# Decoder layer on eight cores: weight loads of four units in rows of 16 KB instead of two in rows of 8 KB

## The edit

The table GROUPS says how many units each load brings, for every kind of weight. For z, o, w_out, w_ff1 and w_ff2 it is four: 2 MB in rows of 16 KB, into four neighbouring places that begin at a multiple of four. The weights lie in DRAM as one block for each load, so a block is contiguous. The loads of the weights before the gates keep their sizes. The row for w_ff2 lists fifteen groups of four and then 2, 1 and 1, which is 64 units; w_ff2 has 32 (KF = 4096 / 128), so its loads are the first eight groups, each of four units, and the last load of the kernel is one of 2 MB. SyncE now waits once for a reader that freed several of the places of a load.

```diff
@@ -108,28 +108,33 @@
 NRING = 7
 LAG = 1
 AHEAD = NRING - LAG
-NRAW, NLATE, NSINGLE = 24, 20, 2
+NRAW, NLATE = 24, 20
+
+WIDTH = {"xdv": S + DW, "kv": KVR, "qa": 2 * QL, "dk": DW, "uq": 2 * QL, "dq": 2 * DW, "ukv": NKVL * DW, "z": FB, "o": FB, "out": FB, "ff1": FB, "ff2": FB}
+GROUPS = {"xdv": [1] * 8, "kv": [2] * 4, "qa": [1] * 4, "dk": [2] * 4, "uq": [1] * 3, "dq": [1] * 4, "ukv": [1] * 2,
+          "z": [4] * 4, "o": [4] * 2, "out": [4] * 2, "ff1": [4] * 8, "ff2": [4] * 15 + [2, 1, 1]}
+LOAD_AT, UNITS_IN, BLOCK_AT = {}, {}, {}
+for _kind, _sizes in GROUPS.items():
+    _first = 0
+    for _g, _size in enumerate(_sizes):
+        UNITS_IN[_kind, _g], BLOCK_AT[_kind, _g] = _size, P * _first * WIDTH[_kind]
+        for _n in range(_size):
+            LOAD_AT[_kind, _first + _n] = (_kind, _g), _n * WIDTH[_kind]
+        _first += _size
 LOADS, SPLITS = [], []
-PAIRED = ("z", "o", "out", "ff1", "ff2")
 
 
 def load_at(unit):
 
     kind, n = unit
-    if kind == "ff2" and n >= KF - NSINGLE:
-        return ("last", n - (KF - NSINGLE)), 0
-    return ((kind, n // 2), n % 2 * FB) if kind in PAIRED else (unit, 0)
+    return LOAD_AT["xdv" if kind == "dv" else kind, n]
 
 
 for _u in UNITS:
+    if load_at(_u)[0] not in LOADS:
+        LOADS.append(load_at(_u)[0])
     if _u[0] == "dv":
-        LOADS.append(("xdv", _u[1]))
         SPLITS.append(("x", _u[1]))
-    elif _u[0] in ("kv", "dk"):
-        if _u[1] % 2 == 0:
-            LOADS.append((_u[0], _u[1] // 2))
-    elif load_at(_u)[0] not in LOADS:
-        LOADS.append(load_at(_u)[0])
     SPLITS += [i for i in ITEMS if i[:2] == _u]
 LN = {u: n for n, u in enumerate(LOADS)}
 SN = {u: n for n, u in enumerate(SPLITS)}
@@ -139,14 +144,11 @@
 def load_of(split):
 
     kind, n = split[:2]
-    if kind == "x":
-        return ("xdv", n), slice(0, S), False
-    if kind == "dv":
-        return ("xdv", n), slice(S, S + DW), True
-    if kind == "ukv":
-        return ("ukv", n), slice(split[2] * DW, (split[2] + 1) * DW), split[2] == NKVL - 1
-    w = {"kv": KVR, "dk": DW}[kind]
-    return (kind, n // 2), slice(n % 2 * w, (n % 2 + 1) * w), n % 2 == 1
+    load, first = LOAD_AT["xdv" if kind in ("x", "dv") else kind, n]
+    w = {"x": S, "dv": DW, "kv": KVR, "dk": DW, "ukv": DW}[kind]
+    first += {"x": 0, "dv": S, "kv": 0, "dk": 0, "ukv": split[-1] * DW}[kind]
+    last_unit = LOAD_AT.get((load[0], n + 1), (None, 0))[0] != load
+    return load, slice(first, first + w), last_unit and kind != "x" and (kind != "ukv" or split[2] == NKVL - 1)
 
 
 def place_of(tile):
@@ -187,10 +189,10 @@
         DONE_AT[load_of(SPLITS[_n])[0]] = _at, SPLITS[_n]
     elif _kind == "unit" and load_at(UNITS[_n])[0] in LN and UNITS[_n][0] not in ("kv", "dk", "ukv"):
         DONE_AT[load_at(UNITS[_n])[0]] = _at, UNITS[_n]
-SIZE = [2 if u[0] in PAIRED else 1 for u in LOADS]
+SIZE = [-(-UNITS_IN[u] * WIDTH[u[0]] // FB) for u in LOADS]
 SLOT, BEFORE = [], []
 for _n, _u in enumerate(LOADS):
-    _s = min(range(0, NRAW + NLATE, SIZE[_n]), key=lambda s: (max(FREE_AT[s:s + SIZE[_n]]), s))
+    _s = min(range(0, NRAW + NLATE, (1, 2, 4, 4)[SIZE[_n] - 1]), key=lambda s: (max(FREE_AT[s:s + SIZE[_n]]), s))
     _all = range(_s, _s + SIZE[_n])
     SLOT.append(_s)
     BEFORE.append([FREED_BY[s] for s in _all])
@@ -349,11 +351,8 @@
 
         def load(u):
 
-            kind, n = u
-            if kind == "last":
-                return a["w_ff2"][(KF - NSINGLE + n) // 2][:, n % 2 * FB:(n % 2 + 1) * FB]
-            packed = {"xdv": "xdv", "z": "w_gate"}
-            return a[packed.get(kind, "w_" + kind)][n]
+            w = UNITS_IN[u] * WIDTH[u[0]]
+            return a["w_" + u[0]][BLOCK_AT[u]:BLOCK_AT[u] + P * w].rearrange("(p n) -> p n", p=P)
 
         def own_tile(buf, tile):
 
@@ -365,7 +364,7 @@
             RAW_COUNT[u] = _count[SLOT[n]]
 
         def raw_place(u):
-            slot, width = SLOT[LN[u]], SIZE[LN[u]] * FB
+            slot, width = SLOT[LN[u]], UNITS_IN[u] * WIDTH[u[0]]
             for places, buf in ((range(NRAW), raw), (AFTER_X, late_x), (AFTER_RING, late_r), (AFTER_VALUES, late_v), (AFTER_LAST, late_k)):
                 if slot in places:
                     first = (slot - places.start) * FB
@@ -389,7 +388,9 @@
         @block.sync
         def _(sp):
             for n, u in enumerate(LOADS):
-                for freed_by, slot in zip(BEFORE[n], range(SLOT[n], SLOT[n] + SIZE[n])):
+                for m, (freed_by, slot) in enumerate(zip(BEFORE[n], range(SLOT[n], SLOT[n] + SIZE[n]))):
+                    if freed_by is not None and freed_by in BEFORE[n][:m]:
+                        continue
                     if freed_by in SN:
                         sp.wait_ge(w_low, SN[freed_by] + 1)
                         if freed_by[0] == "dv":
...
@@ -1228,9 +1230,18 @@
                     gain()
 
 
+def blocks(kind, units):
+
+    w, n = [], 0
+    for size in GROUPS[kind]:
+        w.append(units[n:n + size].transpose(1, 0, 2).ravel())
+        n += size
+    return np.concatenate(w)
+
+
 def by_parts(w, parts):
 
-    return np.ascontiguousarray(w.reshape(-1, parts, P, w.shape[1]).transpose(0, 2, 1, 3).reshape(-1, P, parts * w.shape[1]))
+    return w.reshape(-1, parts, P, w.shape[1]).transpose(0, 2, 1, 3).reshape(-1, P, parts * w.shape[1])
 
 
 def kernel(**inputs):
@@ -1241,22 +1252,23 @@
     shared = {}
 
     w_in = np.asarray(inputs["w_in"])[0]
-    shared["w_qa"], shared["w_kv"] = by_parts(w_in[:, 0:QL], 2), by_parts(w_in[:, QL:C_DQ], 2)
-    shared["w_dq"], shared["w_dk"] = by_parts(w_in[:, C_DQ:C_DQ + DW], 2), by_parts(w_in[:, C_DQ + DW:C_DV], 2)
+    w = {"qa": by_parts(w_in[:, 0:QL], 2), "kv": by_parts(w_in[:, QL:C_DQ], 1),
+         "dq": by_parts(w_in[:, C_DQ:C_DQ + DW], 2), "dk": by_parts(w_in[:, C_DQ + DW:C_DV], 1)}
     w_dv = by_parts(w_in[:, C_DV:C_GATE], 1)
-    shared["w_gate"] = np.concatenate([by_parts(w_in[:, C_GATE + b * D:C_GATE + (b + 1) * D], 2) for b in range(2)])
-    shared["w_o"] = np.concatenate([by_parts(np.asarray(inputs[name])[0], 2) for name in ("w_o_dil", "w_o_mla")])
-    shared["w_out"] = by_parts(np.asarray(inputs["w_out"])[0].reshape(KD, P, D)[BY_PLACE].reshape(D, D), 2)
-    shared["w_ff2"] = by_parts(np.asarray(inputs["w_ff2"])[0], 2)
+    w["z"] = np.concatenate([by_parts(w_in[:, C_GATE + b * D:C_GATE + (b + 1) * D], 1) for b in range(2)])
+    w["o"] = np.concatenate([by_parts(np.asarray(inputs[name])[0], 1) for name in ("w_o_dil", "w_o_mla")])
+    w["out"] = by_parts(np.asarray(inputs["w_out"])[0], 1)[BY_PLACE]
+    w["ff2"] = by_parts(np.asarray(inputs["w_ff2"])[0], 1)
     w_ff1 = np.asarray(inputs["w_ff1"])[0]
-    shared["w_ff1"] = np.concatenate([by_parts(w_ff1[:, b * FB:(b + 1) * FB], 2) for b in range(NFB)])
+    w["ff1"] = np.concatenate([by_parts(w_ff1[:, b * FB:(b + 1) * FB], 1) for b in range(NFB)])
     w_ukv = np.asarray(inputs["w_ukv"]).reshape(KVL, HEADS, NOPE + VD)
-    shared["w_ukv"] = np.concatenate([by_parts(w_ukv[..., :NOPE].reshape(KVL, DW), 2), by_parts(w_ukv[..., NOPE:].reshape(KVL, DW), 2)])
+    w["ukv"] = np.concatenate([by_parts(w_ukv[..., part].reshape(KVL, DW), 2) for part in (slice(0, NOPE), slice(NOPE, None))])
 
...
-    shared["w_uq"] = by_parts(np.concatenate([w_uq[..., :NOPE].reshape(QL, 2, 2 * P), w_uq_rope.reshape(QL, 2, P)], axis=2).reshape(QL, 2 * QL), 1)
+    w["uq"] = by_parts(np.concatenate([w_uq[..., :NOPE].reshape(QL, 2, 2 * P), w_uq_rope.reshape(QL, 2, P)], axis=2).reshape(QL, 2 * QL), 1)
+    shared.update({f"w_{kind}": blocks(kind, units) for kind, units in w.items()})
...
```

More of the change, by code:

```diff
@@ L413, in _ @@
                 sp.dma_start(raw_place(u)[:, first:src.shape[1]], src[:, first:]).then_inc(raw_in[SLOT[n]], 16)
-                if u == ("xdv", KD - 1):
+                if u == ("xdv", len(GROUPS["xdv"]) - 1):
                     sp.dma_start(cst[:, :], a["const"]).then_inc(cst_in, 16)
@@ L426, in own_copy @@
                 pool.wait_ge(w_high, SN[("x", k)] + 1)
-                nc.gpsimd.tensor_copy(xo[:, k, :], raw_place(("xdv", k))[:, 0:OWN]).then_inc(xo_set, 1)
+                u, columns, _ = load_of(("x", k))
+                nc.gpsimd.tensor_copy(xo[:, k, :], raw_place(u)[:, columns.start:columns.start + OWN]).then_inc(xo_set, 1)
             nc.gpsimd.memset(eps[:, 0:1], RMS_EPS).then_inc(eps_set, 1)
@@ L1269 @@
         xdv = np.concatenate([x[order].T.reshape(KD, P, S), w_dv], axis=2)
-        own = dict(shared, xdv=np.ascontiguousarray(xdv), const=constants(core), pos=positions(core),
+        own = dict(shared, w_xdv=blocks("xdv", xdv), const=constants(core), pos=positions(core),
                    cols=np.ascontiguousarray(np.concatenate(columns + [np.tile(order[:OWN], 2)[None, :], np.full((1, P), order[:P].max())]).T.astype(np.float32)))
```

## The program it belongs to

```python
def mla_attention(q_a, kv_a, k_r, g_q_a, w_uq, g_kv_a, w_ukv):
    ...
    q = (rms_norm(q_a, g_q_a) @ w_uq).reshape(B, S, MLA_HEADS, MLA_QK)
    q = jnp.concatenate([q[..., :MLA_NOPE], apply_rope(q[..., MLA_NOPE:], pos)], axis=-1)
    kv = (rms_norm(kv_a, g_kv_a) @ w_ukv).reshape(B, S, MLA_HEADS, MLA_NOPE + MLA_V)
    ...

def hybrid_layer(x, w_in, b_gate, g_q_a, w_uq, g_kv_a, w_ukv, w_o_mla, w_o_dil,
                 w_out, ln1_g, ln1_b, w_ff1, w_ff2, ln2_g, ln2_b):
    B, S, D = x.shape
    proj = x @ w_in
    q_a, kv_a, k_r, qkv_d, gates = jnp.split(proj, SPLITS, axis=-1)
    y_a = mla_attention(q_a, kv_a, k_r, g_q_a, w_uq, g_kv_a, w_ukv) @ w_o_mla
    qkv_d = qkv_d.reshape(B, S, 3, DIL_HEADS, DIL_HEAD_DIM)
    o_b = dilated_attention(qkv_d[:, :, 0], qkv_d[:, :, 1], qkv_d[:, :, 2])
    y_b = o_b.reshape(B, S, DIL_WIDTH) @ w_o_dil
    g = jax.nn.sigmoid(gates.reshape(B, S, N_BRANCH, D) + b_gate)
    mixed = (g[:, :, 0] * y_a + g[:, :, 1] * y_b) @ w_out
    h = layer_norm(ALPHA * x + mixed, ln1_g, ln1_b)
    f = jnp.square(jax.nn.relu(h @ w_ff1)) @ w_ff2
    return layer_norm(ALPHA * h + f, ln2_g, ln2_b)
```

## Where the time went without the edit

| | |
|---|---|
| median of 3 runs | 212.91 us (211.71 to 212.98) |
| the profiled execution | 213.8 us |
| its span on the slowest core (core 2) | 211.8 us |
| spans of the 8 cores | 207.5 to 211.8 us |
| PE busy | 189.9 us (90%) |
| DVE, ACT, POOL busy | 59.9, 61.2, 17.5 us |
| granted clock, mean of each core | 0.964 to 0.977 |
| read from HBM on core 2 | 64.08 MB, 304 GB/s over the span |
| chain that ended last | PE 68%, DMA 20%, ACT 5%, DVE 3% |

### Its profile

How to read it: one execution, slowest core, us unless ns; L and a number is a source line. 1 busy time by engine, 2 the same in 40 slices (tenths; PEclk the granted TensorE clock), 3 DMA queues, 4 the chain that set the end, 5 groups by cost and what they waited for, 6 DMA issues and landing times.

```text
span 211.8 us, 2705 instructions; the slowest of 8 cores (207.5 to 211.8 us)
## 1 busy us (share of the span) xinstructions
PE 189.9 (90%) x1065; PEld 107.7 (51%) x1065; DVE 59.9 (28%) x133; ACT 61.2 (29%) x131; POOL 17.5 (8%) x28
## 2 busy tenths in 40 slices
PE   3199999999999999999999788799999999997670
PEld 0188988899977568243445352433333353332120
DVE  0368733458533023525224231420000000000013
ACT  3257433485500138433533540201111111000000
POOL 0162010000550041300000000000000000000000
PEclk9999999999999999999999999769999999999888
DMA  5899999999999999999999999999999999999401
GB/s 100 244 315 321 339 319 326 327 327 309 348 344 340 334 347 328 344 337 331 340 309 313 317 337 344 339 342 336 344 331 340 344 337 344 331 337 306 159 2 50
DMA packets 12149, 64.50 MB, mean 305 GB/s; under 512 B 1509, under 2 KB 1895, under 8 KB 6122
## 3 DMA queue, kind: packets, MB, share of 16 engines
q1 hardware_dynamic: 11680, 64.12, 91.6%
q10 hardware_dynamic: 458, 0.23, 0.4%
HBM read 64.08 MB, written 0.26 MB: 304 GB/s over the span
## 4 chain that ended last, share of the span: by engine, by line
PE 68%; DMA 20%; ACT 5%; DVE 3%; issue 2%; DVEq 0%; SPq 0%; ACTq 0%
PE bank L922 31%; PE bank L890 26%; DMA raw_loads<-in_w_ff 16%; DMA raw_loads<-in_xdv 3%; PE bank L1108 2%; PE bank L1098 2%; PE bank L1122 1%; ACT kv_then_probabilities L567 1%; DVE bn_statistics L810 1%; PE bank L1165 1%; PE bank L1090 1%; ACT L567 1%; PE bank L1191 1%; PE bank L1144 1%; ACT gates_t L592 1%
## 5 line engine op out<-in xcount | busy, mean ns | idle before, releaser
L890 PE MATMUL bank<-weight_parts,x_t 128*128 128x288 f32 (+1 forms) x168 | 32.2, 356 | 4.8 <-DVE weight_parts L684 4.8
L890 PEld LDWEIGHTS bank<-weight_parts,x_t 128*128 128x128 f32 x168 | 28.4, 202 | 10.0 <-DVE weight_parts L684 6.4
L922 PE MATMUL bank<-raw_loads,hidden_t 128*64 128x512 f32 x80 | 20.3, 637 | 3.3 <-DMA raw_loads<-in_w_ff 3.3
L684 DVE TENSOR_TENSOR weight_parts<-raw_loads,weight_parts 128x512 fp32r<-128x512 f32 (+1 forms) x28 | 17.9, 663 | 15.4 <-ACT weight_parts L484 15.4
L922 PE MATMUL bank<-raw_loads,x_own 128*64 128x512 f32 (+2 forms) x128 | 22.2, 480 | 0.0
L810 DVE BATCH_NORM_STATS2 bn_statistics<-bank 128x6 f32<-128x512 f32 x2 | 1.4, 698 | 73.0 <-PE bank L922 73.0
L484 ACT ACTIVATE weight_parts<-raw_loads 128x512 fp32r<-128x512 f32 (+1 forms) x28 | 15.6, 572 | 18.1 <-PE bank L890 10.0
L890 PE MATMUL bank<-x_t,weight_parts 128*128 128x384 f32 x96 | 17.8, 340 | 0.0
L890 PEld LDWEIGHTS bank<-x_t,weight_parts 128*128 128x128 f32 x96 | 16.5, 188 | 0.9 <-issue 0.9
L922 PE MATMUL bank<-raw_loads,h_t 128*64 128x512 f32 x64 | 14.3, 594 | 0.0
L922 PEld LDWEIGHTS bank<-raw_loads,hidden_t 128*64 128x64 f32 x80 | 5.9, 141 | 15.4 <-issue 11.3
(11 more groups left out here) (172 smaller groups left out, 209.5 us busy)
## 6 DMA issues: line engine op xcount, KB each, us to landing
raw_loads<-in_w_ff SPq DMA_DIRECT2D x18, 1024.0 KB, 33.3
raw_loads<-in_w_gate SPq DMA_DIRECT2D x8, 1024.0 KB, 22.3
late_raw_loads_of_ring<-in_w_ff SPq DMA_DIRECT2D x7, 1024.0 KB, 32.1
raw_loads<-in_xdv SPq DMA_DIRECT2D x7, 512.0 KB, 11.9
raw_loads<-in_w_out SPq DMA_DIRECT2D x3, 1024.0 KB, 24.8
raw_loads<-in_w_dk SPq DMA_DIRECT2D x4, 512.0 KB, 16.3
raw_loads<-in_w_dq SPq DMA_DIRECT2D x4, 512.0 KB, 18.4
raw_loads<-in_w_o SPq DMA_DIRECT2D x2, 1024.0 KB, 18.9
```

The source lines that it names most:

```text
L684: nc.vector.tensor_tensor(dst, src, high.bitcast(F32), ALU.subtract).then_inc(signal, 1)
L890: ins = nc.tensor.matmul(out_, stationary(s), moving(m), start=first and n == 0, stop=last and n == 2)
L922: ins = nc.tensor.matmul(acc[c * OWN:(c + 1) * OWN, 0:w], stationary, raw_place(brought)[:, at:at + w], start=first, stop=last)
```

## Timing with the edit

New time over old: 1.017, so slower.

The changed kernel takes 216.43 us (median of 4 runs, 215.37 to 217.14) against 212.94 us beside it; the ratio is 1.017, 95% interval 1.014 to 1.020. It is slower by 3.5 us.

What follows compares the result with a forecast made beforehand. The prediction took the one queue of loads, and the work behind its last landing, to bound the kernel. Larger rows -1.9, later last landing +0.5 and clock +0.8 summed to -0.6 us: 212.3 us, range 209.2 to 215.2 us.

Steps and rivals of the forecast that it cites:

- What bounds the kernel: Whole kernel: the one queue of loads bounds it; the end follows the last landing, with four units and the norm left.
- The work behind the last landing: At the end: four units stay behind it, 3.7 us at full clock; the last 2 MB load lands about 0.5 us later.
- The clock at the end: Last units: TensorE stalls nearly 3 us before each last group, so more cores get half the clock; 0.8 us added.
- The places: Load buffers, freed only by fours: the tightest loads, such as the gates' third group, keep 4 to 6 us; no dry queue.
- Rows of 16 KB: Loads from the gates on, 49 MB: a 16 KB row takes about 766 ns, 342 GB/s, saving about 1.9 us.
- The forecast's slower case: Memory sets the rate, nothing saved; last four units at half clock behind a later landing: 215.5 us; over 1% slower 0.22.

## Looking back

### Why the prediction was wrong

The change made the kernel 1.7% slower (212.9 to 216.4 us); forecast was 212.3 us, in a range of 209.2 to 215.2 us. The main cause is the end: the last load is now one of 2 MB, none of its four units can be begun before its last byte, and TensorE finishes 4.0 us behind the last landing instead of 1.5 us, in the mean of the cores. A kernel with every load in pairs as before and only this last load of four is as slow as the whole change (ratio 1.018, interval 1.010 to 1.026). The second cause is a queue of loads that ran dry near 58 us; with the gates loaded in pairs again the ratio fell from 1.017 to 1.009.

- **What bounds the kernel** was right: the one queue of loads, and TensorE's work behind what lands last.
- **The work behind the last landing was mis-sized, and this is the step that failed.** The forecast took the four units that the chain shows behind a landing as what follows the last byte, said that this stays, and put down 0.5 us for a last load that lands later than the last pair had. But the chain's landing was that of the last pair; two single units landed 1.3 us and 2.5 us later (core 3: 198.8, 200.1 and 201.3 us), under TensorE's work. Behind the last byte stood only 1.2 to 1.3 us on seven of eight cores. With a last load of 2 MB it is 3.7 us on six of eight, and more on the others. In the forecast's own terms: the last pair had landed at 198.7 us in the mean of the cores, the last load of the changed kernel landed at 201.0 us, and four units follow either. The term was +2.3 us, not +0.5 us. With only the last load changed it was 2.2 us (200.95 us).
- **The clock at the end** was named and sized at 0.8 us. In the changed kernel it fell within the last eight units of cores 4 and 6 (four units took 5.35 us instead of 3.65 us), but not on the slowest core, which had idled 2.6, 3.0 and 1.7 us between its last loads. With pairs up to the last load of four it fell on six of eight cores, each about 1.7 us; the idle stretch before the last load was 3.25 us on one of them, and 2.97 and 3.26 us on the two that kept their clock. What decides it is open.
- **The places failed as well.** The forecast said that the gates' third load keeps 4 to 6 us and the queue doesn't run dry. Its four neighbours were free only when TensorE came to the weights of the query up-projection, so on the slowest core it went out near 58.4 us. The last of the sixteen engines finished the second load at 62.6 us, so by this one the margin was 4.2 us, about as forecast; but the first one had nothing left from 57.6 us on. What failed was to take the sixteen engines as one. A single load (the last of the dilated queries) lay in place 4 and so kept places 5 to 7, free long before, from any load of four until w_out's first at 67.6 us. From 54 to 84 us the cores moved 9.59 MB instead of 10.10 MB. The latest last landing of the eight cores was at 203.4 us instead of 202.5 us; with the gates in pairs again it was 201.0 us, and the mean over the cores 199.7 us instead of 201.0 us.
- **Rows of 16 KB** were to save 1.9 us (of 49 MB; the 96 units are 50.3 MB, which changes the term by under 0.1 us). A packet of 8 KB took 390 ns and one of 16 KB 784 ns in the mean: the same rate, where 766 ns had been forecast. With the queue not dry, the last landings came 0.75 to 1.25 us earlier in the mean of the cores with rows of 16 KB from the output projections on (200.2 us and 199.7 us, against 200.95 us with pairs up to the last load, on the same chip). But that is the last of sixteen engines. In the mean of the sixteen the last load was done only 0.15 us and 0.65 us earlier (197.9 and 197.4 against 198.1 us); for the rest they lay closer together at the end (4.5 and 4.7 us from first to last instead of 5.2 us). So most of the gain is not there, and what draws the engines together in these two kernels is open. The Trainium skill, "HBM Reference", Specifications (TRN2), gives about 358 GB/s to a core when both cores of a pair stream; the 330 to 342 GB/s that the cores here moved from 140 to 180 us at either row size agree with a limit of that kind, though no run here had a core alone.
- **The forecast's slower case**, 215.5 us, was near in the number and half right in its reasons: the rows saved next to nothing and the last landing counted for more, but the slowest core kept its full clock.
- **Sum, from what was measured:** in the mean of the cores the last landing hardly moved (201.2 to 201.0 us: about 1.3 us lost by the places and as much won back behind them), and TensorE ends 2.5 us later behind it, together +2.3 us. The medians differ by 3.5 us. A part of the difference is the traced execution of the kernel before, which took 213.8 us because the clock of core 2 had fallen in its last units; without this core its longest span is 210.6 us, against 214.0 us in the changed kernel, 3.4 us. The causes don't add up strictly: with only the last load of four the clock fell on more cores at the end (TensorE 5.0 us behind the last landing, not 4.0 us), so that it is as slow as the whole change is in part luck. And with only the last four units split into two, one and one the ratio was 1.014 (1.004 to 1.024): then the load of four before them, with eight units behind its landing, sets the end.

The table of the change writes the fine end down, but behind 60 units where w_ff2 has 32; the forecast saw that and priced it too low. Splitting only the last four units and taking the gates back to pairs left 0.5% (ratio 1.005, interval 1.001 to 1.009).

### What to carry to other kernels

In a kernel bound by one stream of loads, read the work behind the last byte from each of the last landings against TensorE's timeline, not from the chain's last transfer: landings under TensorE's work don't stand in the chain. Make the last several loads finer, not only the last one, since each coarse load leaves all its work behind its landing. Whether five pairs and two single units at the end win the time back stays open: they were measured only with TensorE at 0.8125 of its clock on most cores, where the ratio to the kernel before was 0.998 (0.993 to 1.003). Before loads are made larger, walk through the buffers with the fastest of the sixteen engines, and keep small loads out of the places that form a large one.

### What the runs showed of the hardware

- The sixteen engines of one queue drift apart. In the kernel before, core 3, the first engine finished its part of a load 3.5 us before the last one at 20 us, and 7.4 to 8.6 us before it from 140 to 190 us; on the eight cores it was 5.7 us in the mean from 145 to 190 us. In the changed kernel, after the queue had run dry, the distance on core 3 was 1.6 us at 88 us, and 3.5 us at the end. The Trainium skill, "DMA: Bandwidth & Descriptors", Why a DMA increments its semaphore by 16 and not by 1, says that the engines of a DMA finish independently and only the full 16 means that all has landed; the trace agrees.
- Twice the row, twice the time of a packet: 390 ns for 8 KB in the kernel before, 784 ns for 16 KB in the changed one, with all eight cores loading.
- With pairs up to a last load of 2 MB, the granted clock fell from 2.4 to 1.2 GHz for 3.4 us in the last units of six of eight cores, after idle stretches of 2.9 to 3.9 us that followed shorter ones; two cores with stretches of 2.97 and 3.26 us kept 2.4 GHz. In the kernel before, with idle stretches of 0.2 to 1.7 us between pairs, seven of eight cores kept it.
